# First modulation vectors as columns with stationary weights, and x loaded, squared and spread ahead of the scale weights

### Which function is being tuned?

```python
m_lat = split((silu(c) @ w_mod[i] + b_mod[i])[:, None, :], 6, axis=-1)
h_lat = modulate(rmsnorm(x_lat, g_pre_mix[i]), m_lat[0], m_lat[1])
m_ctx = split(silu(c_ctx) @ w_mod[i] + b_mod[i], 6, axis=-1)
h_ctx = modulate(rmsnorm(x_ctx, g_pre_mix[i]), m_ctx[0], m_ctx[1])
# modulate(h, shift, scale) = h * (1 + scale) + shift
...
d = h @ w_dqkv      # the first large matmuls, then attention, ConvFFN, layer 1
```

### Which lines change?

The loads of x come ahead of those of the scale weights and of the first two units. The eight squares of x are no longer added by VectorE: TensorE sums each block by itself, 8 small matmuls a block, all into the same 8 columns of PSUM, through three buffers in turn. The modulation vectors are formed as columns at once: each 128 by 128 piece of the weights is stationary and the two columns of silu(c) stream past, 8 matmuls for each of 8 blocks. The row copies and the transposes go. The spread of the root stands after the second block of scale weights. The splitting of the first two weight units moves behind the scaling of x on VectorE and behind the root on ScalarE. TensorE spins 12 times (128 by 128 by 128, float32) between the two vectors and 8 times after them, where it had spun 14 times between.

```diff
@@ -402,7 +402,7 @@
 
         def sq(n):
 
-            return f(F_ACC) if n in (0, CB) else f((F_SQ if n < CB else F_LATSQ) + (n + 1) % 2 * L)
+            return f(F_SQ + n % 3 * L) if n < CB else f(F_ACC) if n == CB else f(F_LATSQ + (n + 1) % 2 * L)
 
         def two(b):
             return PS[:, b * HALF:(b + 2) * HALF]
@@ -595,14 +594,14 @@
         def _(sp):
 
             sp.dma_start(V[:, :], vecs).then_inc(small_in, 16)
+            for k in range(0, CB, 2):
+                sp.dma_start(f(F_A + k * L, 2 * L).rearrange("p (k n) -> p k n", k=2),
+                             xT[k:k + 2].rearrange("k p n -> p k n")).then_inc(x_in[k // 2], 16)
             for j in range(CB // 2):
                 sp.dma_start(scale_w(2 * j, 2).rearrange("p (k n) -> p k n", k=2),
                              modw[1, 2 * j:2 * j + 2].rearrange("k p n -> p k n")).then_inc(scale_in[j], 16)
             for u in range(2):
                 sp.dma_start(dq_raw(u), units[u]).then_inc(dq_in[u], 16)
-            for k in range(0, CB, 2):
-                sp.dma_start(f(F_A + k * L, 2 * L).rearrange("p (k n) -> p k n", k=2),
-                             xT[k:k + 2].rearrange("k p n -> p k n")).then_inc(x_in[k // 2], 16)
             for k in range(CB):
                 sp.dma_start(shift_w(k), modw[0, k]).then_inc(shift_in[k], 16)
             sp.dma_start(f(F_T, CB * CTX).rearrange("p (k n) -> p k n", k=CB), ctxT.rearrange("k p n -> p k n")).then_inc(ctx_in, 16)
@@ -996,18 +995,12 @@
             act.wait_ge(const_set, 3)
             act.activation(S[:, C_SC:C_SC + 2 * CB:2], V[:, V_C:V_C + CB], ACT.Silu).then_inc(silu_c, 1)
             act.activation(S[:, C_SC + 1:C_SC + 2 * CB:2], V[:, V_CCTX:V_CCTX + CB], ACT.Silu).then_inc(silu_c, 1)
-            for u in range(2):
-                split(u)
             for k in range(CB):
                 act.wait_ge(x_in[k // 2], 16)
                 square_full(k, A(k))
-                if k == 3:
-                    act.wait_ge(rows_done, 1)
-                    copy(ROWS[0:2, 0:HALF], PS[0:2, 0:HALF]).then_inc(row_out, 1)
             std(N_A, D, CB, 1)
-            act.wait_ge(rows_done, 2)
-            act.wait_ge(cols_out, 1)
-            copy(ROWS[0:2, 0:HALF], PS[0:2, 0:HALF]).then_inc(row_out, 1)
+            for u in range(2):
+                split(u)
             act.wait_ge(shift_out, 1)
             for k in range(CB):
                 h_parts(A(k), h(k, 0), S[:, C_MOD + k:C_MOD + k + 1])
@@ -1575,10 +1568,9 @@
 
             def add_square(n):
 
-                first = n in (1, CB + 1)
                 dve.wait_ge(sq_ready, n + 1)
-                if not first:
-                    dve.wait_ge(sq_used, n - 1 if n < CB else n - 2)
+                if n > CB + 1:
+                    dve.wait_ge(sq_used, n - 2)
                 dve.tensor_tensor(f(F_ACC), f(F_ACC), sq(n), ADD).then_inc(sq_used, 1)
 
             def diagonals(at, src, n):
@@ -1634,31 +1626,23 @@
             def ctx_block(k):
                 return f(F_T + k * CTX, CTX)
 
-            def mod_columns(vec, at):
+            def mod_columns(vec, at, b):
 
                 for s, dst in enumerate((C_MOD, C_MODX)):
-                    chain(mod_first(vec, dst, PS[:, 6 * HALF + at + s:6 * HALF + at + 2 * CB:2]))
-
-            for u in range(2):
-                split(u)
-            for k in range(1, CB):
-                add_square(k)
-                if k == 3:
-                    dve.wait_ge(rows_done, 1)
-                    dve.tensor_copy(ROWS[0:2, HALF:L], PS[0:2, HALF:L]).then_inc(row_out, 1)
-                if k == 5:
-                    dve.wait_ge(cols_out, 1)
-                    mod_columns(1, N_SCALE)
-                    gain(C_AV, V_PREMIX, C_MOD + CB, 1)
-                    gain(C_AX, V_PREMIX, C_MODX + CB, 1)
+                    chain(mod_first(vec, dst, bank(b, 2 * CB, at)[:, s:2 * CB:2]))
+
             spread(CB, F_ACC)
+            dve.wait_ge(cols_out, 1)
+            mod_columns(1, N_SCALE, 6)
+            gain(C_AV, V_PREMIX, C_MOD + CB, 1)
+            gain(C_AX, V_PREMIX, C_MODX + CB, 1)
             rt_here()
             for k in range(CB):
                 scaled(x_block, col(C_AV), RT, k)
-            dve.wait_ge(rows_done, 2)
-            dve.tensor_copy(ROWS[0:2, HALF:L], PS[0:2, HALF:L]).then_inc(row_out, 1)
+            for u in range(2):
+                split(u)
             dve.wait_ge(mod_mm, 1)
-            mod_columns(0, N_SHIFT)
+            mod_columns(0, N_SHIFT, 2)
             dve.sem_inc(shift_out, 1)
             dve.sem_inc(mod_out, 2)
             for k in range(CB):
@@ -2384,35 +2368,32 @@
             pe.wait_ge(silu_c, 2)
             pe.wait_ge(small_in, 32)
 
+            def mod_vectors(w, at, k, b):
+
+                for c in range(CB):
+                    mm = pe.matmul(bank(b, 2, at + 2 * c), w[:, c * P:(c + 1) * P], S[:, C_SC + 2 * k:C_SC + 2 * k + 2],
+                                   start=k == 0 and c == 0, stop=k == CB - 1 and c == CB - 1)
+                return mm
+
             spin(16, 5)
             for k in range(CB):
-
+                pe.wait_ge(sq_ready, k + 1)
+                for c in range(CB):
+                    mm = pe.matmul(bank(7, 1, N_A + c), sq(k)[:, c * P:(c + 1) * P], ones[:, 0:1],
+                                   start=k == 0 and c == 0, stop=k == CB - 1 and c == CB - 1)
+                mm.then_inc(sums_out if k == CB - 1 else sq_used, 1)
+            for k in range(CB):
                 pe.wait_ge(scale_in[k // 2], 16)
-                for half in range(2):
-                    mm = pe.matmul(PS[0:2, half * HALF:(half + 1) * HALF], S[:, C_SC + 2 * k:C_SC + 2 * k + 2],
-                                   scale_w(k)[:, half * HALF:(half + 1) * HALF], start=k == 0, stop=k == CB - 1)
-            mm.then_inc(rows_done, 1)
-            pe.wait_ge(row_out, 2)
-            for c in range(CB):
-                mm = pe.transpose(bank(6, 2, N_SCALE + 2 * c), ROWS[0:2, c * P:(c + 1) * P], ident[0:2, 0:2])
+                mm = mod_vectors(scale_w(k), N_SCALE, k, 6)
+                if k == 1:
+                    spread(src=F_ACC)
             mm.then_inc(cols_out, 1)
-            spin(14, 5)
+            spin(12, 3)
             for k in range(CB):
-                if k == 2:
-                    pe.wait_ge(sq_used, CB - 1)
-                    col_sums(F_ACC, N_A, True, True).then_inc(sums_out, 1)
-
                 pe.wait_ge(shift_in[k], 16)
-                for half in range(2):
-                    mm = pe.matmul(PS[0:2, half * HALF:(half + 1) * HALF], S[:, C_SC + 2 * k:C_SC + 2 * k + 2],
-                                   shift_w(k)[:, half * HALF:(half + 1) * HALF], start=k == 0, stop=k == CB - 1)
-                if k == 3:
-                    spread(src=F_ACC)
-            mm.then_inc(rows_done, 1)
-            pe.wait_ge(row_out, 4)
-            for c in range(CB):
-                mm = pe.transpose(bank(6, 2, N_SHIFT + 2 * c), ROWS[0:2, c * P:(c + 1) * P], ident[0:2, 0:2])
+                mm = mod_vectors(shift_w(k), N_SHIFT, k, 2)
             mm.then_inc(mod_mm, 1)
+            spin(8, 0)
 
 
             first_two(U_DQKV, M_DQKV)
```

More of the change, by code:

```diff
@@ L331, in build @@
         sums_out, std_ready, diag_ready, rt_out = sem("sums_out"), sem("std_ready"), sem("diag_ready"), sem("rt_out")
-        rows_done, row_out, cols_out = sem("rows_done"), sem("row_out"), sem("cols_out")
+        cols_out = sem("cols_out")
         ctx_sq, ctx_added, kv_sq, shift_out, h_used, kr_turned, kr_folded = (
@@ L418, in build @@
         CQ, CKV, KRT = [f(F_A + k * L) for k in range(3)], f(3072, KEYS), f(4352, KEYS)
-        ROWS = f(F_RT)
         def tap_diag(i, t):
```

### What did one profiled run look like?

The page is one execution under the profiler, slowest core; times in us unless marked ns, Lnnn a source line. Parts: engine busy times, 40 slices in busy tenths (PEclk is TensorE's granted clock), DMA queues, the critical chain, the costliest instruction groups (busy, mean ns, idle before and its releaser), DMA issues.

```text
span 2474.6 us, 32113 instructions
## 1 busy us (share of the span) xinstructions
PE 2414.3 (98%) x11124; PEld 1955.1 (79%) x11124; DVE 1844.6 (75%) x2786; ACT 1209.1 (49%) x1948; POOL 612.5 (25%) x473
## 2 busy tenths in 40 slices
PE   7989999999899999999999999999999999999998
PEld 3878888888788788888888787766887888888886
DVE  5467676767637988888655879998579888887556
ACT  3356565666643544544454542244645544445542
POOL 0058586874033300010000321100432001010002
PEclk9999998999999999999999999999999999999999
DMA  6046465652432455555865567711314555558655
GB/s 271 27 145 175 124 174 160 187 144 68 136 124 78 120 146 140 141 132 139 247 221 187 179 196 183 157 39 47 115 56 128 146 144 132 134 139 265 211 183 178
DMA packets 153203, 366.31 MB, mean 148 GB/s; under 512 B 14432, under 2 KB 15712, under 8 KB 153056
## 3 DMA queue, kind: packets, MB, share of 16 engines
q1 hardware_dynamic: 107056, 242.69, 28.4%
q0 software_dynamic: 44416, 116.93, 21.9%
q10 hardware_dynamic: 1584, 4.85, 0.6%
HBM read 303.07 MB, written 136.31 MB: 178 GB/s over the span
## 4 chain that ended last, share of the span: by engine, by line
PE 71%; DVE 18%; POOL 4%; DMA 3%; issue 3%; ACT 1%; SPq 0%; DVEq 0%; POOLq 0%; ACTq 0%
PE psum L2305 21%; PE psum L2307 21%; PE psum L2306 21%; DVE acts L2215 3%; DVE acts L2217 3%; PE psum L2521 2%; DMA set<-mod_w 1%; POOL set L837 1%; DVE weights_f32r L1850 1%; PE psum L2510 1%; PE psum L2511 1%; POOL set L836 1%; DVE acts L2219 1%; DMA low<-x_t 1%; POOL low L837 1%
## 5 line engine op out<-in xcount | busy, mean ns | idle before, releaser
L2305 PE MATMUL psum<-acts_f32r,weights_f32r 128*128 128x512 f32 x1536 | 606.4, 395 | 9.3 <-DVE acts_f32r L1610 3.0
L2307 PE MATMUL psum<-acts_f32r,weights_f32r 128*128 128x512 f32 x1536 | 599.1, 390 | 0.0
L2306 PE MATMUL psum<-acts_f32r,weights_f32r 128*128 128x512 f32 x1536 | 598.6, 390 | 0.0
L955 ACT ACTIVATE weights_f32r<-low 128x512 fp32r<-128x512 f32 (+2 forms) x471 | 303.8, 660 | 449.0 <-DVE low L1996 257.4
L2305 PEld LDWEIGHTS psum<-acts_f32r,weights_f32r 128*128 128x128 f32 x1536 | 288.9, 188 | 71.8 <-issue 6.2
L2307 PEld LDWEIGHTS psum<-acts_f32r,weights_f32r 128*128 128x128 f32 x1536 | 288.7, 188 | 61.3
L2306 PEld LDWEIGHTS psum<-acts_f32r,weights_f32r 128*128 128x128 f32 x1536 | 289.1, 188 | 58.7 <-issue 0.5
L862 POOL TENSOR_TENSOR low<-low 128x512 f32<-128x512 f32 x91 | 133.8, 1471 | 691.9 <-ACT low L1194 685.9
L2305 PE MATMUL psum<-high_f32r,weights_f32r 128*128 128x512 f32 (+1 forms) x485 | 192.1, 396 | 0.0
L2307 PE MATMUL psum<-high_f32r,weights_f32r 128*128 128x512 f32 (+1 forms) x485 | 186.9, 385 | 0.0
L2306 PE MATMUL psum<-high_f32r,weights_f32r 128*128 128x512 f32 (+1 forms) x485 | 186.8, 385 | 0.0
(11 more groups left out here) (254 smaller groups left out, 4702.0 us busy)
## 6 DMA issues: line engine op xcount, KB each, us to landing
low<-units SPq DMA_DIRECT2D x130, 512.0 KB, 4.2
set<-mod_w POOLq DMA_DIRECT2D x80, 512.0 KB, 3.9
low<-gated_sums SPq DMA_DIRECT2D x110, 256.0 KB, 4.5
low<-weight_sums SPq DMA_DIRECT2D x88, 256.0 KB, 4.1
gated_sums<-low SPq DMA_DIRECT2D x22, 768.0 KB, 3.5
low<-units SPq DMA_DIRECT2D x66, 256.0 KB, 5.0
weight_sums<-units POOLq DMA_DIRECT2D x14, 1024.0 KB, 10.1
residual<-low SPq DMA_DIRECT2D x48, 256.0 KB, 2.0
```

Of the source, the lines that this page charges most:

```text
L955: return act.activation(out, in_, ACT.Copy, scale=scale)
L2305: pe.matmul(out, wl, xh, start=first, stop=False, skip_group_check=continued)
L2306: pe.matmul(out, wh, xl, start=False, stop=False, skip_group_check=continued)
L2307: return pe.matmul(out, wh, xh, start=False, stop=last, skip_group_check=continued)
```

### What were the times without the change?

| quantity | value |
|---|---|
| median of 3 runs | 2483.79 us (2473.08 to 2486.47) |
| the profiled execution | 2476.99 us, span 2474.6 us |
| PE busy | 2414.3 us (98% of the span) |
| VectorE / ScalarE / GpSimd busy | 75% / 49% / 25% |
| mean granted TensorE clock | 0.987 |
| start of the first large matmul | 55.34 us |

### Did it help?

The kernel now needs 1.4% more time.

The changed kernel takes 2513.27 us (median of 4 runs, 2508.45 to 2514.57) against 2478.43 us for the kernel before in its 4 runs: ratio 1.0137, 95% interval 1.0095 to 1.0179. The profiled execution took 2513.53 us, span 2511.4 us, mean granted clock 0.975 (0.987 before). The time, 35 us more, lies just inside the forecast range, and far from its likeliest value of 2490 us.

What follows compares the result with a forecast made beforehand. TensorE bounds the start: 10.3 us, then sums 15, scale vector 15, spread 2, spins 2.8, shift vector 15, ending at 56 to 60.3 us; first large matmul 4 to 8 us late, net 3 to 8 us more: 2490 us, range 2475 to 2514.

Steps and rivals of the forecast that it cites:

- TensorE becomes the limit ahead of the first large matmul: Before the first large matmul: TensorE limits, VectorE doesn't, its scaling and moved splits ending near 56 us.
- The small matmuls are twice 128 records for the vectors and 128 for the sums: Sums and vectors on TensorE: each vector becomes 64 small matmuls, 128 records; the column sums grow from 16 records to 128.
- The price of a small matmul: Sums and vectors: 0.117 us a record, from 16 column-sum records in 1.88 us, so 15 us per 128; alternatively 0.105 us.
- The first large matmul at 59 to 63 us: End of the start-up chain: the first large matmul begins at 59 to 63 us, 4 to 8 us late.
- The 8 spins behind the shift vector: Just before the first large matmul: the last spins may spare 2 us of half-rate start after the idle stretch.
- The main danger: Long stretches of one- and two-column matmuls lose the 2.4 GHz clock, adding 20 to 40 us; three chances in ten.
- Small matmuls may run faster back to back: Sums and vectors at 0.06 us a record: x and VectorE limit, first large matmul at about 48 us, 2476 us in all.
- x about 10 us sooner: Start of the kernel: x lands about 10 us sooner; seven additions of squares, row copies and transposes leave the path.

### Why the likeliest time was wrong by 23 us, and what set it

The forecast was 2490 us as the likeliest time, with a range of 2475 to 2514 us; measured were 2513.27 us.

**The cause.** Small matmuls that stream one or two columns behind each reload of a 128 by 128 tile keep TensorE busy and yet let its granted clock fall to 0.50, the 1.2 GHz level. The changed kernel has 384 such records, with only the spread of the root (4 records) and 24 records of spins between them, and TensorE is the whole chain there: they took 76.3 us, and the first large matmul started 43.8 us late. With 128 columns streaming in each of them, and otherwise the same work, they took 42.9 us at a granted clock of 1.00, the first large matmul started 37.5 us earlier than in the changed kernel, and the kernel took 2478.87 us, a ratio of 1.0011 (0.9996 to 1.0027) to the kernel before. That is nearly the whole loss of 1.37%.

**Step by step:**

- *TensorE becomes the limit ahead of the first large matmul.* Right. The chain of waits of the changed kernel is TensorE from 10.86 us on, and VectorE idled 16.61 us for the shift vector.
- *The small matmuls are twice 128 records for the vectors and 128 for the sums.* Right, to the record.
- *The price of a small matmul, 0.117 us a record, or 0.105 at best.* This is the term of the sum that failed. Measured were 0.190 to 0.212 us. The price came from bursts of 16 records that stood between wide matmuls, and it holds where the clock holds: the records with wide streams took 0.112 us, and in a kernel with spins between the groups 16 narrow ones took 1.84 us where the clock read 1.00 and 3.41 us where it read 0.50.
- *The first large matmul at 59 to 63 us.* It started at 99.12 us. With the clock held, by wide streams, it started at 61.65 us: the sum was right but for this one term. The missing 37.5 us are 33.4 us in the small matmuls, 1.9 us in the spread (3.62 instead of 1.72), 2.4 us in the 24 records of spins (5.03 instead of 2.68) and 0.3 us from the end of the shift vector to the first large matmul, less 0.5 us by which the sums began later with the wide streams (11.35 instead of 10.86).
- *The 8 spins behind the shift vector (16 records) may spare 2 us of half-rate start.* They did not. They ran at half clock themselves, 3.62 us, and the first large matmuls still took 0.43 us each as before. Behind wide streams the same spins took 1.95 us and the large matmuls went on at 0.23 us.
- *The main danger, thin matmuls that don't hold the clock, 20 to 40 us, three chances in ten.* This is what happened, and 35 us is what it cost. The direction and the size were named, the weight was too small. The forecast held that no row shows such a stretch of thin matmuls longer than 2 us, and the rows that it rested on bear that out. The trace before did hold a hint, in the one-column sums for later modulation vectors, which stand close together between matmuls of the attention. Its timeline:

```profile
281.71 0.95 PE L2338 MATMUL psum<-ones,low 128*128 128x1 f32 x8
282.52 0.63 PE L2521 MATMUL psum<-ident,low 128*128 128x128 f32 x4
282.99 0.95 PE L2338 MATMUL psum<-ones,low 128*128 128x1 f32 x8
...
284.57 1.22 PE L2338 MATMUL psum<-ones,set 128*128 128x1 f32 x8
...
287.93 1.71 PE L2338 MATMUL psum<-ones,set 128*128 128x1 f32 x8
```

and its window:

```profile
279.00:290.00 11.00, 11.00 (x64) 10.07 (x64) 6.23 (x16) 4.58 (x8) 0.19 (x1) 0.78 0.07 25
```

  The first eight records take 0.95 us and the last eight 1.71 us, while TensorE is busy all the time and the mean clock is 0.78. Wider matmuls stand between them, so the rows are a hint and no proof. A forecast that had looked up the costliest instance of the new operation, and not only its nearest one, would have met this.
- *Small matmuls may run faster back to back, at 0.06 us a record, and then 2476 us in all.* Not seen in any run: at the full clock a record took 0.105 to 0.122 us (1.68 to 1.95 us for 16).
- *x about 10 us sooner, additions and row copies off the path.* True (the third square of x, which waits for the second load, starts at 9.29 instead of 22.26 us), and worth nothing here: with only the load order, the order of work and the later splits of the change the kernel took 2477.07 us, a ratio of 1.0013 (0.9993 to 1.0034) to the kernel before. That kernel kept the additions and the row copies; the one with wide streams had neither and was no faster, since TensorE was its limit (2478.87 us).

**The range held by a narrow margin.** 2513.27 us lies 0.7 us inside its upper end. It was drawn wide enough for a part of the danger that came true, and that was judgement; but the 43.8 us at the start, added to the 2478.43 us of the kernel before, make 2522 us, and that the time stayed inside rests on the 7 to 9 us that came back later and that no step of the forecast had. That part was luck.

**Which part cost what.** With VectorE adding the squares again, and the vectors still as columns, the kernel took 2500.13 us and its first large matmul started at 83.07 us, 16.0 us earlier than changed; with the vectors as rows besides, it took 2477.07 us and started that matmul at 58.59 us, another 24.5 us earlier. So the columns cost more than the sums. The time shows the second step clearly, 23 us between kernels timed side by side; the first, 13 us, is within the intervals of the two ratios (1.0137 and 1.0111).

**What was not foreseen.** Some 7 us were given back between the first large matmul and the end of the attention, where the clock read 0.98 instead of 0.97. That the change did it is not shown, and executions of the kernel before differ among themselves by more (2468.29 to 2484.36 us in 19).

**What the pages say.** The Trainium skill, on the page "TensorE: Matmul & The Clock Gate", in the section "Part 1: The HAM clock gate", says that the clock follows how busy TensorE has been. The runs agree only if busy is not what the profile counts as busy: the clock was 0.50 in stretches in which PE was busy for 4.00 of 4.00 us. The section "HAM oscillation — how this bites in real kernels" of that page of the Trainium skill looks for the fall in idle gaps between bursts. Here there were none, so the measurement goes beyond the page.

### What carries over to other kernels?

Price a small matmul at both levels of the clock (here 0.105 to 0.122 and 0.19 to 0.21 us a record), and before forecasting a long run of them look in the trace for any place where several stand together and compare their first with their last. A busy TensorE does not mean a full clock: with the same reloads of the stationary tile, the clock read 1.00 with 128 columns streaming behind each and fell to 0.50 with one or two. Widths in between were not tried. So turning a matmul round, from a few wide streams to many thin ones, can cost nearly twice what its record count says, and slows the wide work right behind it too. If thin work has to be on the path, repeating its columns up to 128 cost almost nothing here (0.112 us a record).

### What did the runs show of the hardware that was not expected?

- Streaming 64 to 128 times as many columns made the small matmuls faster by a factor of 1.78 (76.3 us against 42.9 us).
- Four spins behind each group of 16 thin records (0.95 us of wide work after 1.8 us of thin) did not hold the clock: it fell 9 us after the first thin records and stayed at 0.50 for most of the stretch, and the kernel took 2541.35 us. During 32 wide records in a row it rose to 1.00, and it lasted through 9 us of the same mixture before it fell again.
- Two columns wide on the stationary side is no such case: with silu(c) stationary and 512 columns streaming, the clock read 1.00 over both vectors.
- Much of the spread between executions of one kernel goes with the clock: of 19 of the kernel before, the seven with a mean clock of 0.985 to 0.987 took 2476.14 to 2484.36 us, and the four with 0.990 or 0.991 took 2468.29 to 2473.64 us.
